# A half-size product's 544 PSUM columns as 288 + 256 side by side, in place of 272 + 272 with a hole

## The chip, the core and the metric

The kernel runs on one core of a Trainium2 chip. The metric is the device time of one execution in microseconds (us), the median of several runs. A core has TensorE for matrix products (its results go to PSUM, 128 partitions by 8 banks of 512 fp32 columns each), VectorE (DVE), ScalarE (ACT) and GpSimd (POOL) for elementwise work, SyncE (SP), which issues the transfers here, and SBUF as working memory.

## What is computed

Two layers of a mixer are applied to 1024 prompt rows and 64 sample rows, 1088 rows of width 1024. Each layer begins with one wide projection; the rest (a gated convolution, a chunked retention, two output projections and a merge) is built from its columns:

```python
h = rmsnorm(x, g)
p = h @ w_in                      # (1088, 1024) @ (1024, 9216)
hc, b, c, z_a, q, k, v, z_r, g_a, g_r = jnp.split(p, split_at, axis=-1)
a = ((b * conv(c * hc)) * silu(z_a)) @ w_a
r = (head_norm(retention(q, k, v)) * silu(z_r)) @ w_r
x = x + (sigmoid(g_a) * a + sigmoid(g_r) * r) @ w_o
```

## The kernel before

Activations lie transposed, features on the partitions and the 1088 rows of `x` as columns (`COLS`). An fp32 product is made of three products of split operands, high by high, high by low and low by high.

The wide projection is done in pairs of output tiles (`PAIRS`, 34 for each layer, 68 in all). A pair is a block product that is computed with seven half-size products (`M1` to `M7`) in place of eight: the 1024 features are cut in two halves, the 1088 columns in two halves of `HALF` = 544, and the two output tiles of the pair are the third cut. The weight operands of the seven products are quadrants of the pair's weights or sums of them. POOL makes the sums (`sA`, `sB`, L702 to L717), ACT the high parts (`s_hi`, L828), POOL and DVE the low parts (`s_lo`, L691 and L1166). The operands on the side of the activations (`t_hi`, `t_lo`) are made once for each layer; each is a tile of 4 rows of 544 columns in every partition.

`product` (L1602 to L1611) issues one half-size product: 4 slices `k` of the contraction, 3 split terms `t`, and 2 pieces `p` of the 544 columns, 24 matmuls, each with its own weight load just ahead of it. 7 products by 24 by 68 pairs are 11,424 matmuls, all recorded under L1608. The seven products go to four regions of PSUM. A region is two neighbouring banks, `r` and `r + 1`; each piece fills columns 0 to 271 (`PART` = 272) of one bank, and columns 272 to 511 of both banks stay free. `region(r)` (L258) gives the two pieces to the readers as a view with a step of 512 columns between them, and `parts` (L261) cuts a contiguous row of 544 in SBUF in the same way.

Two readers empty the regions. `take` (ACT, L831 to L838) copies a region to `snap` after M1, M5, M6 and M7; `combine` (DVE, L1168 to L1178) adds a region to a `snap` and writes half of an output tile `E` after M2, M3, M7 and M4. That is four of each in a pair, 272 of each in all. `pair` (L1613) holds the waits of TensorE: for the low parts of the next weight operand (`s_low_pool`, `s_low_dve`), for `snapped` before a region that was copied out is written again, and for `combined` before a region that was added out is written again. The order of the seven products is written out by hand, M1, M2, M5, M6, M3, M7, M4, and each engine's program is in the order of the code.

Other matmuls of the kernel, with other widths: `row_tile` (L1650) cuts 1088 columns in 364, 364 and 360; `out_unit` (L1871) at the end cuts them in 384, 384 and 320; the retention (L1657 to L1659, L1738 to L1740) uses 256 columns; transposes (L1670, L1688, L1754) use 128.

Of the kernel before, what the change touches and what calls it, by code (L numbers as in the profile page):

```python
# [7 lines left out]
ALU = mybir.AluOpType  # L8
ACT = mybir.ActivationFunctionType
# [13 lines left out]
BANK = 512  # L23
HALF = COLS // 2
PART = HALF // 2
THIRD = 364
LAST = COLS - 2 * THIRD
EPS = 1e-6
# [42 lines left out]
def pair_buffers(n):  # L71

    kind, m = PAIRS[n]
    if kind in "AVK" or (kind == "G" and m % 2 == 1):
        return 0, 1
    return 2, 3
# [38 lines left out]
def build(nc, x_prompt, x_sample, state_conv, state_ret, norm_g, w_in, conv_w, w_a, w_r, w_o, final_g,  # L115
          rope_c, head_c, ident_c, y_prompt, y_sample, conv_p, ret_p, conv_s, ret_s, x_keep):
    with ExitStack() as ctx:
# [10 lines left out]
        def place(name, shape, dtype, offset=None):  # L128
            n = 2 if dtype == BF16 else 4
            for s in shape[1:]:  # L130
                n *= s
            if offset is None:
                offset = at[0]
                at[0] += (n + 31) // 32 * 32
            return nc.alloc_sbuf_tensor_at(name, shape, dtype, offset=base + offset)
# [51 lines left out]
        snap = [place(f"snap{i}", [P, HALF], F32) for i in range(4)]  # L187
# [64 lines left out]
        ps = ctx.enter_context(nc.psum_tensor("ps", [P, 8, BANK], F32))  # L252
        psf = ps[:, :, :].rearrange("p b n -> p (b n)")

        def slot(s):
            return ps[:, 3 * s:3 * s + 3, 0:THIRD]

        def region(r):  # L258
            return ps[:, r:r + 2, 0:PART]

        def parts(a):  # L261
            return a.rearrange("p (c n) -> p c n", n=PART)

        def slot_pieces(s):

            return ((ps[:, 3 * s:3 * s + 2, 0:THIRD], lambda a: a[:, 0:2 * THIRD].rearrange("p (c n) -> p c n", c=2)),
                    (ps[:, 3 * s + 2, 0:LAST], lambda a: a[:, 2 * THIRD:COLS]))

# [22 lines left out]
        def sem(name):  # L291
            return ctx.enter_context(nc.semaphore(name))
# [16 lines left out]
        product_done, snapped, combined = sem("product_done"), sem("snapped"), sem("combined")  # L309
# [45 lines left out]
        def chunk_cols(c):  # L355
            return (c * CHUNK, CHUNK) if c < NCH else (SAMP, DEC)
# [5 lines left out]
        def late_part(p):  # L362

            return (0, EARLY_COLS) if p == 0 else (EARLY_COLS, COLS)
# [389 lines left out]
        def _(act):  # L754
# [7 lines left out]
            do = nc.scalar.activation  # L762
# [12 lines left out]
            for c in range(NCH - 1):  # L775
                square_rows(c)
                if c % 2 == 0:
                    act.wait_ge(rows_turned, c + 1)
                    a, n = chunk_cols(c)
# [51 lines left out]
            def take(l, n, i):  # L831
                g = l * NP + n
                act.wait_ge(product_done, 7 * g + (M1, M5, M6, M7)[i] + 1)
                if g:
                    act.wait_ge(combined, 4 * (g - 1) + (1, 3, 2, 4)[i])
                if n == 0:
                    act.wait_ge(t_added, 16 * (l + 1))
                do(parts(snap[i][:, :]), region((0, 4, 0, 0)[i]), ACT.Copy).then_inc(snapped, 1)  # L838

            def swap(l, n, j):  # L840

# [80 lines left out]
            for l in range(LAYERS):  # L922
# [27 lines left out]
                for n in range(NP):  # L950
                    more = n + 1 < NP
                    if n and PAIRS[n - 1][0] != "A":
                        finish(l, n - 1)
                    take(l, n, 0)
                    if more:
                        high_w(l, n + 1, M1)
                    if n and PAIRS[n - 1][0] == "A":
                        finish(l, n - 1)
                    if more:
                        high_w(l, n + 1, M2)  # L960
                    take(l, n, 1)
                    if more:
                        high_w(l, n + 1, M5)
                    take(l, n, 2)
                    if more:
                        high_w(l, n + 1, M6)
                        high_w(l, n + 1, M3)
                    else:
                        high_prod(l, 0)
                        high_prod(l, 1)  # L970
                    if PAIRS[n][0] == "K":
                        swap(l, n, 0)
                    take(l, n, 3)
                    if more:
                        high_w(l, n + 1, M7)
                        high_w(l, n + 1, M4)
                    else:
                        high_prod(l, 2)
                        high_prod(l, 3)
# [81 lines left out]
            for i in range(2 * KT):  # L1061
                p, m = divmod(i, KT)
                a, b = late_part(p)
# [17 lines left out]
        def _(dve):  # L1081
            V_ = nc.vector
            tt, stt = V_.tensor_tensor, V_.scalar_tensor_tensor
# [12 lines left out]
            for c in (1, 3, 5, 7, NCH):  # L1096
                dve.wait_ge(rows_turned, c + 1)
                a, n = chunk_cols(c)
                b = 3 * BANK * (c % 2)
# [48 lines left out]
            def gate_first(l, i):  # L1148
# [8 lines left out]
                b0, b3 = G_BANKS[j][0], G_BANKS[j][3]  # L1157
                tt(parts(XB[j][:, 0:3 * PART]), ps[:, b0:b0 + 3, 0:PART], parts(rs[:, 0:3 * PART]), ALU.mult)
                i = tt(XB[j][:, 3 * PART:COLS], ps[:, b3, 0:PART], rs[:, 3 * PART:COLS], ALU.mult)
                i.then_inc(g_scaled, 1)  # L1160
# [7 lines left out]
            def combine(l, n, q):  # L1168

                g = l * NP + n  # L1170
                b = pair_buffers(n)[(0, 0, 1, 1)[q]]
                dve.wait_ge(product_done, 7 * g + (M2, M3, M7, M4)[q] + 1)
                dve.wait_ge(snapped, 4 * g + (1, 3, 4, 4)[q])
                dve.wait_ge(e_stored[b], 16 * (l * STORES[b] + STORES_BEFORE[n][b]))
                dve.wait_ge(out_dve, l * DVE_OUTS[NP] + DVE_OUTS[n])
                out = E[b][:, 0:HALF] if q in (0, 3) else E[b][:, HALF:COLS]
                psum, kept_part = region((2, 4, 0, 6)[q]), parts(snap[(0, 2, 1, 3)[q]][:, :])
                tt(parts(out), psum, kept_part, ALU.add).then_inc(combined, 1)  # L1178

            def tap(w, back):  # L1180
                for out, u, n in ((0, 2, SEQ), (SAMP, 2 + U_SAMP, DEC)):
# [134 lines left out]
            for l in range(LAYERS):  # L1316
# [126 lines left out]
                for m in range(KT):  # L1443
                    dve.wait_ge(unit_done, l * NU + U_R + m + 1)
                    dve.wait_ge(gr_loaded[m % 2], 16 * (l * (KT // 2) + m // 2 + 1))
                    for psum, cols in slot_pieces(m % 2):
                        i = tt(cols(XB[m % 2]), psum, cols(XB[m % 2]), ALU.mult)
# [10 lines left out]
                for m in range(KT):  # L1458
# [3 lines left out]
                    for psum, cols in slot_pieces(m % 2):  # L1462
                        i = tt(cols(xm), psum, cols(xm), ALU.add)
# [39 lines left out]
            for i in range(2 * KT):  # L1503
                p, m = divmod(i, KT)
                a, b = late_part(p)
# [30 lines left out]
        def _(pe):  # L1536
            mm, turn = nc.tensor.matmul, nc.tensor.transpose
# [4 lines left out]
            for c in range(NCH + 1):  # L1542
# [3 lines left out]
                _, n = chunk_cols(c)  # L1546
                src = x_rows[:, c, :] if c < NCH else X1[0:DEC, 0:D]
                for k in range(KT):
                    a = 3 * BANK * (c % 2) + k * n
                    i = turn(psf[:, a:a + n], src[:, k * P:(k + 1) * P], I[0:n, 0:n])  # L1550
# [23 lines left out]
            def gate_unit(l, i_):  # L1574
# [9 lines left out]
                for k in range(KT):  # L1584
# [7 lines left out]
                    for t, (w, part) in enumerate(((w_hi, t_hi), (w_lo, t_hi), (w_hi, t_lo))):  # L1592
                        if i_ == 0 and t == 2:
                            pe.wait_ge(act_ready, l * KT + k + 1)
                        for blk in range(4):
                            src = part[(left, right)[blk // 2]]
                            i = mm(ps[:, G_BANKS[j][blk], 0:PART], w[u % 2][:, k * P:(k + 1) * P],  # L1597
                                   src[:, k % 4, (blk % 2) * PART:(blk % 2 + 1) * PART],
                                   start=(k == 0 and t == 0), stop=(k == KT - 1 and t == 2))
                i.then_inc(unit_done, 1)  # L1600

            def product(l, n, j):  # L1602

                r, operand = REGION[j], (B11, B21, T1_, T2_, B22, T3_, T4_)[j]
                for k in range(4):
                    for t, (s, b) in enumerate(((s_hi, t_hi), (s_hi, t_lo), (s_lo, t_hi))):
                        for p in range(2):
                            i = mm(ps[:, r + p, 0:PART], s[j][:, k, :], b[operand][:, k, p * PART:(p + 1) * PART],  # L1608
                                   start=(FRESH[j] and k == 0 and t == 0), stop=(k == 3 and t == 2),
                                   skip_group_check=True)  # L1610
                i.then_inc(product_done, 1)  # L1611
# [31 lines left out]
            def row_tile(u, slot_, k, tiles, split, count):  # L1643

                hi, lo = tiles[k][0], tiles[k][1]
                for t, (w, b) in enumerate(((w_hi, hi), (w_lo, hi), (w_hi, lo))):
                    if t == 2:
                        pe.wait_ge(split, count)
                    for c, cn in enumerate((THIRD, THIRD, LAST)):
                        i = mm(ps[:, 3 * slot_ + c, 0:cn], w[u % 2][:, k * P:(k + 1) * P], b[:, c * THIRD:c * THIRD + cn],  # L1650
                               start=(k == 0 and t == 0), stop=(k == KT - 1 and t == 2))
# [105 lines left out]
            for l in range(LAYERS):  # L1757
# [7 lines left out]
                for h in range(HEADS):  # L1765
                    hn = l * HEADS + h
                    for step in range(2 * KT):
                        m, k = 2 * h + step // KT, step % KT
# [209 lines left out]
```

## Time and profile before

| what | us |
|---|---|
| median of 3 runs | 2302.34 (2302.29 to 2303.24) |
| span of the profiled execution, first to last instruction | 2300.6 |
| what lies around that span, against the median | 1.7 |
| TensorE busy with matmuls in the profiled execution | 2280.7 |

The span is cut in stages. The two stretches in which only the half-size products run on TensorE begin at 85.15 us and 1215.49 us of the span, one for each layer, and last 706.81 us each. In a row of a chain, "x5640" means that so many matmuls follow one another without any other instruction ending later; dividing the time by the count gives the spacing from one matmul's start to the next one's. A matmul's own duration in a row (288 ns for 272 columns) is longer than this spacing, because matmuls overlap; it is no price.

### The profile page before, as it was taken

How to read it: one execution, taken by the hardware profiler on the slowest of the kernel's cores; microseconds unless marked ns; L12 is line 12 of the kernel's file. 1: busy time of each engine (PE TensorE's matmuls, PEld its weight loads, DVE VectorE, ACT ScalarE, POOL GpSimd, SP SyncE). 2: the span in 40 equal slices, each digit the busy share in tenths (PEclk: the TensorE clock that was granted, in tenths of full speed). 3: DMA queues.
4: the chain of work that ended last, by engine and by line, in shares of the span. 5: the costliest groups of instructions: out<-in, count | busy, mean ns of one | idle time of the engine just before them, and what ended most of it. 6: DMA issues, size and time to landing. Idle time of an engine off the chain costs nothing.

```text
span 2300.6 us, 40644 instructions
## 1 busy us (share of the span) xinstructions
PE 2280.7 (99%) x17005; PEld 2259.3 (98%) x17005; DVE 1377.4 (60%) x1486; ACT 870.0 (38%) x1366; POOL 903.3 (39%) x603
## 2 busy tenths in 40 slices
PE   8999999999999999999999999999999999999998
PEld 7999999999999999999999999999999999999998
DVE  6776777556663565643476776774566536556434
ACT  6433333344444444322233333334334444333133
POOL 3555665566555300000047556554655651000000
PEclk9999999999999999999999999999999999999999
DMA  8222122234333565554452222223343326656444
GB/s 300 85 75 65 48 75 66 78 122 133 128 103 113 200 214 193 184 168 124 134 172 75 66 61 62 66 66 111 128 133 108 103 95 229 223 193 207 124 151 133
DMA packets 260519, 294.06 MB, mean 128 GB/s; under 512 B 9032, under 2 KB 218224, under 8 KB 260336
## 3 DMA queue, kind: packets, MB, share of 16 engines
q1 hardware_dynamic: 260176, 291.40, 39.0%
q8 instruction: 135, 2.21, 0.4%
q14 instruction: 48, 0.39, 0.1%
q10 hardware_dynamic: 160, 0.05, 0.0%
HBM read 206.84 MB, written 84.57 MB: 127 GB/s over the span
## 4 chain that ended last, share of the span: by engine, by line
PE 94%; issue 2%; POOL 1%; DVE 1%; DMA 1%; ACT 0%; SPq 0%; DVEq 0%; POOLq 0%; ACTq 0%
PE ps L1608 61%; PE ps L1650 21%; PE ps L1871 3%; PE ps L1597 2%; PE ps L1659 1%; PE ps L1657 1%; PE ps L1658 1%; PE ps L1754 1%; PE ps L1699 1%; PE ps L1688 1%; DMA w_raw<-in_w_in_dram 1%; POOL s_lo L691 0%; DVE t_lo L1145 0%; PE ps L1670 0%; PE ps L1738 0%
## 5 line engine op out<-in xcount | busy, mean ns | idle before, releaser
L1608 PE MATMUL ps<-t_hi,s_lo 128*128 128x272 f32 x3808 | 788.1, 288 | 0.0
L1608 PE MATMUL ps<-t_hi,s_hi 128*128 128x272 f32 x3808 | 787.4, 288 | 0.5 <-ACT snap L838 0.5
L1608 PE MATMUL ps<-t_lo,s_hi 128*128 128x272 f32 x3808 | 785.0, 288 | 0.0
L1608 PEld LDWEIGHTS ps<-t_hi,s_hi 128*128 128x128 f32 x3808 | 598.8, 188 | 0.9 <-issue 0.9
L1608 PEld LDWEIGHTS ps<-t_lo,s_hi 128*128 128x128 f32 x3808 | 598.5, 189 | 0.0
L1608 PEld LDWEIGHTS ps<-t_hi,s_lo 128*128 128x128 f32 x3808 | 594.4, 189 | 0.0
L1178 DVE TENSOR_TENSOR e<-ps,snap 128x544 f32<-128x544 f32 x272 | 195.9, 723 | 518.6 <-PE ps L1608 390.3
L691 POOL TENSOR_TENSOR s_lo<-w_pair,s_hi 128x512 fp32r<-128x512 f32 x136 | 230.1, 1692 | 322.2 <-ACT s_hi L828 322.2
L838 ACT ACTIVATE snap<-ps 128x544 f32<-128x544 f32 x272 | 169.2, 622 | 433.6 <-PE ps L1608 433.2
L828 ACT ACTIVATE s_hi<-w_pair 128x512 fp32r<-128x512 f32 x204 | 127.6, 628 | 169.2 <-PE ps L1608 167.2
L702 POOL TENSOR_TENSOR sA<-w_pair 128x512 f32<-128x512 f32 x68 | 89.3, 1313 | 220.1 <-DVE s_lo L1166 220.1
L725 POOL TENSOR_TENSOR power<-means,neg_half 128x4 f32<-128x4 f32 (+1 forms) x24 | 22.5, 938 | 326.5 <-DVE means L1274 326.5
L828 ACT ACTIVATE s_hi<-sA 128x512 fp32r<-128x512 f32 x136 | 85.3, 627 | 139.3 <-PE ps L1608 74.5
L882 ACT ACTIVATE w_hi<-w_raw 128x1024 fp32r<-128x1024 f32 x52 | 55.2, 1061 | 200.9 <-PE ps L1650 73.5
L680 POOL TENSOR_TENSOR w_hi<-w_raw,zero 128x1024 fp32r<-128x1024 f32 x12 | 23.3, 1946 | 258.3 <-PE ps L1650 178.6
L705 POOL TENSOR_TENSOR sB<-sA,w_pair 128x512 f32<-128x512 f32 x68 | 113.6, 1670 | 0.0
L714 POOL TENSOR_TENSOR sA<-w_pair,sB 128x512 f32<-128x512 f32 x68 | 109.0, 1603 | 5.3
L691 POOL TENSOR_TENSOR s_lo<-sA,s_hi 128x512 fp32r<-128x512 f32 x68 | 96.2, 1415 | 36.5 <-ACT s_hi L828 36.5
L1182 DVE SCALAR_TENSOR_TENSOR X<-U,par,X 128x1024 f32<-128x1024 f32 x64 | 95.4, 1531 | 13.8 <-ACT X L856 13.3
L691 POOL TENSOR_TENSOR s_lo<-sB,s_hi 128x512 fp32r<-128x512 f32 x68 | 96.3, 1416 | 8.1 <-ACT s_hi L828 8.0
L717 POOL TENSOR_TENSOR sB<-w_pair 128x512 f32<-128x512 f32 x68 | 94.4, 1388 | 5.3
L1650 PE MATMUL ps<-prod_hi,w_hi 128*128 128x364 f32 (+1 forms) x384 | 89.2, 341 | 0.0
(242 smaller groups left out, 3722.7 us busy)
## 6 DMA issues: line engine op xcount, KB each, us to landing
w_pair<-in_w_in_dram SPq DMA_DIRECT2D x136, 512.0 KB, 5.1
w_raw<-in_w_o_dram SPq DMA_DIRECT2D x24, 512.0 KB, 5.1
xs<-x_keep SPq DMA_DIRECT2D x16, 544.0 KB, 6.3
prod_keep<-e SPq DMA_DIRECT2D x16, 544.0 KB, 2.7
v_keep<-e SPq DMA_DIRECT2D x16, 544.0 KB, 7.0
z_keep<-e SPq DMA_DIRECT2D x16, 544.0 KB, 3.7
prod_raw<-prod_keep SPq DMA_DIRECT2D x16, 544.0 KB, 6.2
vT<-v_keep SPq DMA_DIRECT2D x16, 544.0 KB, 7.5
```

Of the source, the lines that this page charges most:

```text
L691: tt(s_lo[j][:, :, :], src, s_hi[j][:, :, :].bitcast(F32), ALU.subtract).then_inc(s_low_pool, 1)
L702: tt(sA[:, :, :], quadrant(l, n, 1, 0), quadrant(l, n, 1, 1), ALU.add).then_inc(s_added, 1)
L705: tt(sB[:, :, :], sA[:, :, :], quadrant(l, n, 0, 0), ALU.subtract).then_inc(s_added, 1)
L714: tt(sA[:, :, :], quadrant(l, n, 0, 1), sB[:, :, :], ALU.subtract).then_inc(s_added, 1)
L717: tt(sB[:, :, :], quadrant(l, n, 0, 0), quadrant(l, n, 1, 0), ALU.subtract).then_inc(s_added, 1)
L828: do(s_hi[j][:, :, :], a, ACT.Copy).then_inc(s_high, 1)
L838: do(parts(snap[i][:, :]), region((0, 4, 0, 0)[i]), ACT.Copy).then_inc(snapped, 1)
L1178: tt(parts(out), psum, kept_part, ALU.add).then_inc(combined, 1)
L1182: i = stt(X1[:, out:out + n], U[:, u - back:u - back + n], par[:, w:w + 1], X1[:, out:out + n], ALU.mult, ALU.add)
L1608: i = mm(ps[:, r + p, 0:PART], s[j][:, k, :], b[operand][:, k, p * PART:(p + 1) * PART], start=(FRESH[j] and k == 0 and t == 0), stop=(k = ...
L1650: i = mm(ps[:, 3 * slot_ + c, 0:cn], w[u % 2][:, k * P:(k + 1) * P], b[:, c * THIRD:c * THIRD + cn], start=(k == 0 and t == 0), stop=(k == ...
L1871: j = mm(ps[:, b, 0:n], w[u % 2][:, k * P:(k + 1) * P], src[:, a:a + n], start=(k == 0 and t == 0), stop=(k == KT - 1 and t == 2))
```

## The change

A constant `WIDE` = 288 is added. `region(r)` becomes one contiguous row of 544 columns that crosses the border of banks `r` and `r + 1`: it starts 288 columns ahead of the border, at column 224 of bank `r`, and ends at column 255 of bank `r + 1`. `product` issues the two pieces as 288 and 256 columns, so that each matmul stays in one bank. The second piece of the moving operand thus starts at column 288 of a `t` row in place of 272. `take` and `combine` read one row and no longer cut `snap` and `E` in parts. Sums, waits and tiles stay as they were.

```diff
+WIDE = 288
 ...
         def region(r):
-            return ps[:, r:r + 2, 0:PART]
+            a = (r + 1) * BANK - WIDE
+            return psf[:, a:a + HALF]
 ...
-                do(parts(snap[i][:, :]), region((0, 4, 0, 0)[i]), ACT.Copy).then_inc(snapped, 1)
+                do(snap[i][:, :], region((0, 4, 0, 0)[i]), ACT.Copy).then_inc(snapped, 1)
 ...
-                psum, kept_part = region((2, 4, 0, 6)[q]), parts(snap[(0, 2, 1, 3)[q]][:, :])
-                tt(parts(out), psum, kept_part, ALU.add).then_inc(combined, 1)
+                psum, kept_part = region((2, 4, 0, 6)[q]), snap[(0, 2, 1, 3)[q]][:, :]
+                tt(out, psum, kept_part, ALU.add).then_inc(combined, 1)
 ...
-                        for p in range(2):
-                            i = mm(ps[:, r + p, 0:PART], s[j][:, k, :], b[operand][:, k, p * PART:(p + 1) * PART],
+                        for at_, n in ((0, WIDE), (WIDE, HALF - WIDE)):
+                            i = mm(region(r)[:, at_:at_ + n], s[j][:, k, :], b[operand][:, k, at_:at_ + n],
```

No instruction is added, removed or moved on any engine; on ACT, DVE, POOL and SP the rows of the programs read as before, and on TensorE the shapes differ. Here is TensorE's program before at the end of one product and the start of the next (`s_hi_131` and `s_lo_138` are the high and low weight operand of the one, `s_hi_132` and `s_lo_139` of the next; "x2" are the two pieces):

```order
L1608 MATMUL ps<-t_hi,s_hi_131 128x272 x2
L1608 MATMUL ps<-t_lo,s_hi_131 128x272 x2
L1608 MATMUL ps<-t_hi,s_lo_138 128x272 x2
L1608 MATMUL ps<-t_hi,s_hi_132 128x272 x2
L1608 MATMUL ps<-t_lo,s_hi_132 128x272 x2
L1608 MATMUL ps<-t_hi,s_lo_139 128x272 x2
```

And this is the same place now (the line is two further down):

```order
L1610 MATMUL ps<-t_hi,s_hi_131 128x288
L1610 MATMUL ps<-t_hi,s_hi_131 128x256
L1610 MATMUL ps<-t_lo,s_hi_131 128x288
L1610 MATMUL ps<-t_lo,s_hi_131 128x256
L1610 MATMUL ps<-t_hi,s_lo_138 128x288
L1610 MATMUL ps<-t_hi,s_lo_138 128x256
L1610 MATMUL ps<-t_hi,s_hi_132 128x288
L1610 MATMUL ps<-t_hi,s_hi_132 128x256
L1610 MATMUL ps<-t_lo,s_hi_132 128x288
L1610 MATMUL ps<-t_lo,s_hi_132 128x256
```

The order of the operands is the same; only the widths alternate now.

## Rows read from the trace of the kernel before

**Rows 1.** Page, parts 1 and 2: TensorE's busy time, and its granted clock in 40 slices.

```profile
PE 2280.7 (99%) x17005; PEld 2259.3 (98%) x17005; DVE 1377.4 (60%) x1486; ACT 870.0 (38%) x1366; POOL 903.3 (39%) x603
...
PEclk9999999999999999999999999999999999999999
```

**Rows 2.** Chain, whole span: start us, us, what; the stretches of half-size products.

```profile
85.15 706.81 PE ps L1608 x5640
...
1215.49 706.81 PE ps L1608 x5640
```

**Rows 3.** Busy time by stretch, the same two: us, PE, PEld, DVE, ACT, POOL, clock, DMA.

```profile
85.15:791.96 706.81, 706.81 (x5641) 706.81 (x5642) 438.68 (x439) 274.12 (x428) 405.58 (x268) 1.00 0.30 96
1215.49:1922.30 706.81, 706.81 (x5641) 706.81 (x5642) 439.16 (x439) 274.10 (x428) 405.53 (x268) 1.00 0.31 96
```

**Rows 4.** Waits of TensorE: us in total, times, longest us.

```profile
PE ps L1597 <- POOL w_lo L682: 2.8, 1, 2.8
...
PE ps L1608 <- ACT snap L838: 0.5, 2, 0.3
```

**Rows 5.** Chain in 200 to 700 us, within the first stretch of products: 272 columns.

```profile
199.90 500.23 PE ps L1608 x3993
```

**Rows 6.** Groups by form: matmuls of products, then evictions: busy us, mean ns, idle before.

```profile
L1608 PE MATMUL ps<-t_hi,s_hi 128*128 128x272 f32 x3808 | 787.4, 288 | 0.5 <-ACT snap L838 0.5
...
L1178 DVE TENSOR_TENSOR e<-ps,snap 128x544 f32<-128x544 f32 x272 | 195.9, 723 | 518.6 <-PE ps L1608 390.3 <-ACT snap L838 122.9 <-issue 0.2
L838 ACT ACTIVATE snap<-ps 128x544 f32<-128x544 f32 x272 | 169.2, 622 | 433.6 <-PE ps L1608 433.2
```

**Rows 7.** Groups by form: evictions in one row (1024 columns) and in pieces (768, 728).

```profile
L1297 DVE TENSOR_TENSOR z<-ps,z 128x1024 f32<-128x1024 f32 x16 | 19.6, 1224 | 22.9 <-PE ps L1754 22.8
...
L993 ACT ACTIVATE V_hi<-ps 128x1024 fp32r<-128x1024 f32 x8 | 8.2, 1023 | 16.5 <-PE ps L1688 16.5
...
L1515 DVE TENSOR_TENSOR x_end<-ps,x_end 128x768 f32<-128x768 f32 x8 | 7.7, 958 | 38.6 <-PE ps L1871 38.6
...
L894 ACT ACTIVATE X<-ps 128x728 f32<-128x728 f32 x16 | 12.5, 778 | 60.2 <-PE ps L1650 60.2
```

**Rows 8.** Chain in 816.9 to 818.3 us, one matmul in each row: 256 columns.

```profile
817.07 0.12 PE ps L1657
...
818.03 0.12 PE ps L1659
818.15 0.17 PE ps L1650
```

**Rows 9.** Timeline of PE: start us, us, what; 320 columns.

```profile
2277.23 0.31 PE L1871 MATMUL ps<-m_hi,w_lo 128*128 128x320 f32 x1
...
2278.11 0.31 PE L1871 MATMUL ps<-m_hi,w_lo 128*128 128x320 f32 x1
```

**Rows 10.** Timeline of PE: 384 columns, two matmuls in a row.

```profile
2231.69 0.51 PE L1871 MATMUL ps<-m_hi,w_lo 128*128 128x384 f32 x2
...
2233.42 0.33 PE L1871 MATMUL ps<-m_hi,w_hi 128*128 128x384 f32 x1
```

**Rows 11.** Timeline of PE: 364, 364 and 360 columns, three matmuls in a row.

```profile
999.78 0.66 PE L1650 MATMUL ps<-o_hi,w_lo 128*128 128x364 f32 x3
1000.28 0.66 PE L1650 MATMUL ps<-o_lo,w_hi 128*128 128x364 f32 x3
1000.78 0.66 PE L1650 MATMUL ps<-o_hi,w_hi 128*128 128x364 f32 x3
```

**Rows 12.** Chain, whole span: eight transposes of 128 columns.

```profile
793.46 0.87 PE ps L1670 x8
```

## The prediction

> **What bounds the kernel now.** I began with the page: TensorE is busy with matmuls in 99% of the span, at full granted clock in every slice, while the next engine, DVE, is at 60% [rows 1]. A busy TensorE can still be a waiting one, so the chain comes next. In it the half-size products form one unbroken piece in each layer, 5640 matmuls in 706.81 us, the same in both layers [rows 2]; together 1413.6 of the 2300.6 us. In these stretches the clock stands at 1.00, its level of 2.4 GHz, and DVE, ACT and POOL are busy for 439, 274 and 406 of the 707 us [rows 3]. The waits then tell whether anything holds TensorE: in the products it waited for a `snap` copy twice, 0.5 us in the whole span [rows 4]. So in these stretches nothing but the spacing of the matmuls themselves sets the time. The reader is to see a stage bound by one number, nanoseconds from one matmul's start to the next, and an edit that changes the widths behind that number.
>
> That number before: 500.23 us for 3993 matmuls, 125.28 ns each [rows 5], so 250.56 ns for a pair of 272s.
>
> **The change, part by part.**
>
> *Evictions.* `combine` takes 723 ns and `take` 622 ns, 272 times each [rows 6]. Would one row be faster than two pieces? The other evictions say no. On DVE one row of 1024 columns takes 1224 ns and two pieces of 384 take 958 ns; on ACT one row of 1024 takes 1023 ns and two pieces of 364 take 778 ns [rows 7]. A line from 544 in two pieces to 1024 in one row has a slope of (1224 - 723)/480 = 1.044 ns for a column on DVE, which gives 957 ns at 768 columns, where 958 is measured, in pieces; on ACT (1023 - 622)/480 = 0.835 ns, which gives 776 ns at 728 columns, where 778 is measured, in pieces. One row and two pieces lie on one line within 2 ns, so I expect 723 and 622 ns again. The 1024-column rows cross a bank's border too, so the crossing is priced in them. Bounds: 20 ns either way would be 272 x 0.02 = 5.4 us on each engine, but not on the path: DVE idles 390 us and ACT 433 us for the products [rows 6], and TensorE waited 0.5 us for them [rows 4]. Cost and gain in the sum: 0, covered by the product that runs on other banks meanwhile (24 x 125.28 ns = 3.0 us, against evictions of 0.7). Were that cover gone, the whole 622 or 723 ns would show at each product that re-uses a region; nothing here takes it away, since the products get longer if anything.
>
> *Matmuls.* 11,424 of 272 columns become 5712 of 288 and 5712 of 256; the weight loads stay one for one. The sum of the columns is the same, so the question is what a matmul costs beyond its columns. I read the spacing for each width that the trace has, and take off the columns at 2.4 GHz:
>
> - 256 columns: nine matmuls from 817.07 to 818.15 us [rows 8], 120.0 ns; less 106.7 leaves 13.3.
> - 320 columns: six from 2277.23 to 2278.11 [rows 9], 146.7 ns; less 133.3 leaves 13.3.
> - 384 columns: ten from 2231.69 to 2233.42 [rows 10], 173 ns; less 160 leaves 13.
> - 364, 364, 360: six from 999.78 to 1000.78 [rows 11], 166.7 ns on average; less 151.1 leaves 15.6.
> - 272 columns: 125.28 [rows 5]; less 113.3 leaves 11.9.
>
> So 256, 320 and 384 lie on one straight line, columns plus 13.3 ns, and 272 lies 1.4 ns under it; the line would give 126.7 there. The 256 now has a row of its own: 120.0. The 288 has none; its neighbours bound it. Below: the 272's extra, 120.0 + 11.9 = 131.9 ns. Above: that of the uneven thirds, 120.0 + 15.6 = 135.6. On the line it takes 133.3, half way between the 256 and the 320. I take the line, because 288 starts and ends, like 256, 320 and 384 and unlike 272 and 364, on a multiple of 32 columns, and three rows out of three of that kind are on it.
>
> A pair then takes 133.3 + 120.0 = 253.3 ns, 2.78 more than 250.56. Over the 2 x 5640 matmuls of the two stretches, 5640 pairs: 5640 x 2.78 = +15.7 us. The other 72 pairs of pieces run in the lead-in of each layer among waits for POOL, and are worth 0.2 us at most; left out. With the bounds of the 288 the sum goes from 5640 x (251.9 - 250.56) = +7.6 us to 5640 x (255.6 - 250.56) = +28.4 us.
>
> What else could take these us up? Behind each stretch TensorE goes straight into `row_tile`, without a wait [rows 2, 4], so the lengthening is passed on in full. The span becomes 2300.6 + 15.7 = 2316.3 us; the median lies 1.7 us above the span, so 2302.34 + 15.7 = 2318.0 us.
>
> **The rivals.**
>
> *The sum of columns is what counts: no change.* If the 11.9 ns of the 272s belongs to this loop (its operands, its alternation of two banks) and not to the width, a 288 takes 131.9 and a 256 takes 118.6 ns, a pair 250.56 again, and the time stays at 2302.3 us. For it: the stretch repeats to 0.01 us in both layers [rows 2], so its spacing is a fixed property of something. Against: the 256s of the retention sit at 120.0, not 118.6. It decides where the mean extra of the two new widths falls under 12.4 ns: a pair is then under 251.4 and the rise under 5640 x 0.82 = 4.6 us. [...]
>
> *The short matmul runs nearer to the pace of the weight loads: faster.* Eight transposes of 128 columns, each with its weight load, take 0.87 us [rows 12], 109 ns each, so a load and a small matmul can follow at that. If a 256 behind a 288 ran half way between 120.0 and 109, at 114.5, a pair would take 247.8, 5640 x -2.76 = -15.5 us: 2286.8 us. Against: 256s in a row, with nothing ahead to wait for, stay at 120.0 [rows 8].
>
> *The new starts cost more: slower still.* A piece now starts at column 288 of a `t` row and at column 224 of a bank. Where starts are uneven, in the thirds, the extra is 15.6 ns [rows 11]. With that on both pieces a pair takes 226.7 + 31.2 = 257.9, 5640 x 7.3 = +41 us: 2343 us. Against: 288 and 224 are multiples of 32, while 364 and 728 aren't.
>
> *The change does not do what it says* has no price of its own: if the evictions keep their 723 and 622 ns, as I expect, one row has brought nothing, and the sum above is unchanged.
>
> **How the numbers follow.** The line of the three widths gets 0.59, no change 0.24, faster 0.10, slower still 0.07. The likeliest is the line: 2318.0 us, a rise of 0.68%. About 0.2%, 4.6 us, is what a measurement of this kernel can tell from no change. The forecast's own range is 2310 to 2322 us: down to the lower bound of the 288 (+7.6 us, 2309.9), and up by 0.7 ns for a pair, about what the hundredths of a us in [rows 8 to 10] leave open; the upper bound of the 288 comes from the uneven thirds and is counted with "slower still". The range for 8 in 10 has to reach down over "no change" (0.59 + 0.24 = 0.83): from 2299 to 2322 us; the two ends, faster and slower still, are left out. Faster by over 0.2%: 0.10. Within 0.2%: 0.24. Slower by over 0.2%: 0.59 + 0.07 = 0.66.
>
> **What would show each step.** In the changed kernel the two stretches of products should last 706.8 + 7.8 = 714.7 us each, with the rest of the span as it was; the matmuls' starts should alternate by 133 and 120 ns. `combine` and `take` should read 723 and 622 ns within 10. TensorE's waits for `snap` should stay under 1 us. The prediction is wrong if the stretches keep 706.8 us (the columns alone count), if they get shorter (the extra falls with the new widths), or if TensorE waits within them.

## The result and the profile after

The changed kernel takes 2287.07 us, the median of 4 runs (2286.49 to 2288.06), against 2302.45 us before (2302.29 to 2303.24). The ratio is 0.9933 with a 95% interval of 0.9922 to 0.9945: faster by 15.4 us, where 15.7 us slower was forecast.

The page of the changed kernel, part 1, is the line to hold against [rows 1]; TensorE is still busy throughout, for 15.8 us less:

```profile
PE 2264.9 (99%) x17005; PEld 2243.5 (98%) x17005; DVE 1381.9 (60%) x1486; ACT 869.7 (38%) x1366; POOL 904.7 (40%) x603
```

The chain of the changed kernel (start us, us, what), as in [rows 2], shows the two stretches of half-size products:

```profile
86.10 699.02 PE ps L1610 x5640
...
1208.60 699.16 PE ps L1610 x5640
```

Each is still one unbroken piece of 5640 matmuls, now 7.79 and 7.65 us shorter than 706.81. The sum, 15.4 us, is the difference of the medians. (The two profiled executions differ by 14.4 us, 2300.6 against 2286.2, because the first stretch begins 0.95 us later in the second, at 86.10 in place of 85.15 us.) The chain in 200 to 700 us gives the spacing without the stretch's edges, as in [rows 5]:

```profile
199.88 500.14 PE ps L1610 x4037
```

That is 123.89 ns a matmul, 247.78 for a pair of 288 and 256, against 125.28 and 250.56. The busy time by stretch, as in [rows 3], has the clock at 1.00 on both sides, so no clock has been won:

```profile
86.10:785.12 699.02, 699.02 (x5641) 699.02 (x5642) 441.06 (x439) 274.07 (x428) 406.50 (x268) 1.00 0.31 97
1208.60:1907.76 699.16, 699.16 (x5641) 699.09 (x5642) 440.03 (x439) 273.54 (x428) 406.42 (x268) 1.00 0.31 97
```

The evictions, which are the copies and additions that empty PSUM (groups by form, as in [rows 6]), and TensorE's wait for them, as in [rows 4]:

```profile
L1180 DVE TENSOR_TENSOR e<-ps,snap 128x544 f32<-128x544 f32 x272 | 195.7, 722 | 498.2 <-PE ps L1610 379.1 <-ACT snap L840 114.7 <-issue 0.2
L840 ACT ACTIVATE snap<-ps 128x544 f32<-128x544 f32 x272 | 168.7, 620 | 417.1 <-PE ps L1610 416.7
```

```profile
PE ps L1610 <- ACT snap L840: 0.6, 2, 0.3
```

722 and 620 ns in one row, 723 and 622 in two pieces, and a wait of 0.6 us in all: reading one row has brought nothing that counts.

So the gain is all in what a matmul costs beyond its columns. From the matmuls' start times, the 288s follow at 130.4 ns on average and the 256s at 117.4, which leaves 10.4 and 10.7 ns beyond the columns; the 272s had 11.9, and the forecast's line 13.3.

### The profile page after: what moved, and what is told of

Same layout as the page of the kernel before. It is cut to its first block, busy times and chain, and to the rows that moved or that the text cites. A ratio compares the mean times of both kernels' runs of the same rounds, so it can differ in the third digit from the quotient of the medians.

```text
span 2286.2 us, 40644 instructions
## 1 busy us (share of the span) xinstructions
PE 2264.9 (99%) x17005; PEld 2243.5 (98%) x17005; DVE 1381.9 (60%) x1486; ACT 869.7 (38%) x1366; POOL 904.7 (40%) x603
## 4 chain that ended last, share of the span: by engine, by line
PE 94%; issue 2%; DVE 1%; POOL 1%; ACT 1%; DMA 0%; DVEq 0%; ACTq 0%; POOLq 0%
PE ps L1610 61%; PE ps L1652 21%; PE ps L1873 3%; PE ps L1599 2%; PE ps L1661 1%; PE ps L1659 1%; PE ps L1660 1%; PE ps L1756 1%; PE ps L1701 1%; PE ps L1690 1%; POOL s_lo L693 0%; DVE t_lo L1147 0%; PE ps L1672 0%; PE ps L1740 0%; PE ps L1742 0%
## 5 line engine op out<-in xcount | busy, mean ns | idle before, releaser
L1610 PE MATMUL ps<-t_lo,s_hi 128*128 128x288 f32 x3808 | 783.7, 287 | 0.0
L1610 PE MATMUL ps<-t_hi,s_lo 128*128 128x288 f32 x3808 | 780.4, 286 | 0.0
L1610 PE MATMUL ps<-t_hi,s_hi 128*128 128x288 f32 x3808 | 775.5, 285 | 0.6 <-ACT snap L840 0.6
L1610 PEld LDWEIGHTS ps<-t_hi,s_hi 128*128 128x128 f32 x3808 | 581.2, 188 | 1.1 <-issue 1.0
L1610 PEld LDWEIGHTS ps<-t_hi,s_lo 128*128 128x128 f32 x3808 | 581.7, 188 | 0.0
L1610 PEld LDWEIGHTS ps<-t_lo,s_hi 128*128 128x128 f32 x3808 | 579.7, 188 | 0.0
```

Source lines behind the costliest of these rows:

```text
L1610: i = mm(region(r)[:, at_:at_ + n], s[j][:, k, :], b[operand][:, k, at_:at_ + n], start=(FRESH[j] and k == 0 and t == 0), stop=(k == 3 and ...
```

## Experiments: the widths, the PSUM row, or the addresses

In what follows the spacing is that of the stretch, its time divided by 5640. Each row shown is from the chain of the kernel named: start us, us, what, the first of the two stretches. Except for e11 and e16 each kernel ran once; the weight lies on the stretch, which in kernels with the same addresses modulo 256 bytes repeats to 0.04 us. "Starts" are the bytes at which the two pieces begin in a row of the moving operand, which is the one streamed past the weights. The rows are 2176 bytes apart from one slice `k` to the next, 128 bytes modulo 256; the weights of the slices are 512 bytes apart.

**The PSUM row alone.** The contiguous row and the one-row evictions stay, the widths go back:

```diff
-WIDE = 288
+WIDE = 272
```

> Of the change this keeps the contiguous PSUM row and the one-row evictions, and goes back to 272 + 272 columns (the row starts at column 240 of a bank). Theory PLACE (the place in PSUM or the evictions brought the gain): spacing as after the change, 123.9 ns for a matmul, stretches of 699 us, some 2287 us in all. Theory WIDTH (the split of the columns, by the widths or by the start of the second piece, brought it): spacing as before, 125.3 ns, stretches of 706.8 us, some 2302 us.

```profile
85.63 706.81 PE ps L1610 x5640
```

2302.88 us, and to the hundredth the stretch of before. A contiguous row across the border of the banks, and the evictions in one row, have no part in it. What is left of the change is the split of the columns.

**The same widths in the other order.**

```diff
-WIDE = 288
+WIDE = 256
```

> The contiguous row as 256 + 288 columns: the same two widths, the other order, so the second piece starts at column 256 of a row of the moving operand (1024 bytes) in place of 288 (1152 bytes). Theory WIDTHS ALONE (a 288 costs 130.4 and a 256 costs 117.4 ns, wherever they start): 123.9 ns on average, stretches of 699 us. Theory START (the start address of a moving piece against that of the weights sets what a matmul costs beyond its columns): another mean spacing, off 123.9 by 0.5 ns or more, stretches off 699 by 3 us or more, of unknown sign; 126.7 ns and 714.5 us where the line of the other stages (columns plus 13.3 ns) holds.

```profile
85.83 703.68 PE ps L1610 x5640
```

2296.87 us, 124.77 ns: less than half of the gain. The two widths are the same as after the change; the order differs, and with it the second start (1024 in place of 1152 bytes). So a width doesn't have a price of its own. The second start alone is moved in e9 below.

**Only the weights moved.** Nothing about the matmuls changes but the place of the ring of split weights:

```diff
+        at[0] += 64
         ring = at[0]
```

> The changed kernel with the ring that holds the split weights moved up by 64 bytes in every partition; widths, starts of the moving pieces and PSUM are as after the change. Theory START (moving reads and weight loads meet in SBUF, and what counts is where the one starts against the other): the spacing moves off 123.9 ns by 0.3 or more, and the pattern of the single spacings (131, 119, 129, 119 ...) changes. Theories WIDTHS ALONE and PLACE: 123.9 ns, the same pattern, stretches of 699 us.

```profile
84.76 708.35 PE ps L1611 x5640
```

2305.15 us, 125.59 ns. A move of the weights by 64 bytes takes away the whole gain and more: theory START holds, WIDTHS ALONE and PLACE fall. The tiles laid out behind the ring move along, among them some that ACT, DVE and POOL use. They aren't the cause: by the start times the 24 spacings of a product repeat within 2 ns through the first stretch, here as after the change, whatever these engines are doing. In the same trace the other loops moved too. This is the timeline of PE (start us, us, what) in the loop of 384 columns, whose weights lie in the same ring:

```profile
2190.15 0.52 PE L1874 MATMUL ps<-m_hi,w_hi 128*128 128x384 f32 x2
2190.50 0.52 PE L1874 MATMUL ps<-m_hi,w_lo 128*128 128x384 f32 x2
2190.86 0.52 PE L1874 MATMUL ps<-m_lo,w_hi 128*128 128x384 f32 x2
2191.21 0.52 PE L1874 MATMUL ps<-m_hi,w_hi 128*128 128x384 f32 x2
```

Six matmuls in 1.06 us are 176.7 ns, where the kernel before has 173 [rows 10]. So one of the three points on the forecast's line moves when only an address moves.

**256 twice.** Columns 256 to 287 left out:

```diff
-for at_, n in ((0, WIDE), (WIDE, HALF - WIDE)):
-    i = mm(region(r)[:, at_:at_ + n], ...
+for to, at_, n in ((32, 0, 256), (288, 288, 256)):
+    i = mm(region(r)[:, to:to + n], ...
```

> Both pieces are 256 columns wide, from columns 0 and 288 of the moving rows (columns 256 to 287 are left out of the product; the readers take 32 old columns in their place). Theory LOOP (a 256 costs 117.4 ns in this loop whatever its neighbour): 5640 x 117.4 = 662 us for a stretch. Theory LINE (a matmul costs its columns plus 13.3 ns, and only the alternation of two widths brought it down): 120.0 ns, 677 us. Theory PACE (a 256 can go down towards the pace of the weight loads, 109 ns, only where a longer matmul stands before it): 120 ns or more too.

Here the chain in 200 to 700 us, since TensorE begins to wait later in the stretch:

```profile
199.98 273.46 PE ps L1610 x2300
...
473.46 0.64 ACT snap L840
```

The kernel takes 2236.00 us, with 512 of the 544 columns. 118.9 ns is neither LOOP's 117.4 nor LINE's 120.0. It leaves PACE without support as well, since a 256 goes under 120 with no longer matmul ahead of it. Beside the question, the rows show where the cover of the evictions ends: at 119 ns a matmul, TensorE waits for ACT and DVE in a pair with DVE's rotary work (L1249 to L1252).

## Experiments: how far the addresses reach

**272 + 272 with the weights at 64 bytes.** The edits of e1 and e3 together.

> The pieces of 272 + 272 (touching) with the weight ring moved up by 64 bytes. With 288 + 256 that move took the mean spacing from 123.9 to 125.6 ns. Theory START (where a moving read starts against the weight load sets the extra, for any widths): the spacing leaves 125.3 ns by 0.3 or more, by a sign not known ahead. Rival ONLY UNEQUAL (only alternating widths feel the weights' place): 125.3 ns and stretches of 706.5 us.

```profile
86.09 705.24 PE ps L1611 x5640
```

2300.25 us, 125.04 ns. The change of 0.28 ns is just short of the 0.3 that START had asked for, but 1.57 us in a stretch that otherwise repeats to 0.04 us is no chance, so ONLY UNEQUAL falls: the old widths feel the weights' place as well, but less, and the other way.

**The weights at 128, 256 and 512 bytes**, with 288 + 256. Small tiles of those sizes are placed ahead of the ring in place of behind it, as here for 128:

```diff
+conv_keep = place("conv_keep", [P, 4 * KT], F32)
 ring = at[0]
 ...
-conv_keep = place("conv_keep", [P, 4 * KT], F32)
```

> 288 + 256 with the weight ring moved up by 128 bytes. Theory START: neither 123.9 (no move) nor, most likely, 125.6 ns (64 bytes); the pieces start at multiples of 128 bytes, so the four slices of a product change places among themselves and the mean stays nearer to 123.9 than at 64 bytes: 123.5 to 124.5. Rival PARITY (only an odd multiple of 64 bytes hurts): 123.9 exactly.

> 288 + 256 with the weight ring moved up by 256 bytes. Theory START with a period of 512 bytes (the length of a weight load in a partition): as at 128, a spacing of its own in 123.3 to 124.5 ns; with a period of 256 bytes: 123.9 ns, the pattern of single spacings as after the change.

> A control: the weight ring moved up by 512 bytes, the length of one weight load in a partition. Theory START with a period of 512 bytes or a divisor of it: 123.9 ns and the same pattern of single spacings as after the change, stretches of 699 us. If the spacing changes, the period is longer, or moving tiles by any distance matters through something else.

```profile
85.39 698.98 PE ps L1610 x5640
```

```profile
84.90 698.98 PE ps L1610 x5640
```

```profile
85.06 698.98 PE ps L1610 x5640
```

In this order 2285.95, 2286.66 and 2286.64 us, and one stretch of 698.98 us to the hundredth. The mean alone fits START and PARITY alike, so the single spacings have to tell. These are the first 12 of one product (two slices of six matmuls, ns from start to start, worked out of the traces' start times; a ns more or less from product to product):

```
after the change  131 119 129 118 128 119 | 126 113 135 117 134 117
weights + 128     126 113 135 117 134 118 | 131 119 129 118 128 119
weights + 256     131 119 129 118 128 119 | 126 113 135 117 134 117
weights + 512     131 119 129 118 128 119 | 126 113 135 117 134 118
```

By 256 or 512 bytes nothing changes; by 128 bytes the slices change places, which is what the rows' own step of 128 bytes modulo 256 does from one slice to the next. The period is 256 bytes. That what counts is the distance between rows and weights, and not the place of the one or the other, is tested by e15 below.

**32 bytes.**

```diff
+        at[0] += 32
         ring = at[0]
```

> 288 + 256 with the weight ring moved up by 32 bytes. If the addresses count in blocks of 64 bytes, 32 bytes either change nothing (123.9 ns) or as much as 64 bytes (125.6 ns). If they count finer, a number of its own.

```profile
85.40 708.37 PE ps L1611 x5640
```

2303.33 us, 125.60 ns, the same mean as with 64 bytes, by another pattern of single spacings. In the products 32 and 64 bytes thus cost the same; elsewhere they don't act alike. The loop of 384 and 320 columns has a piece of 408 matmuls, nearly all of 384, in the chain of the changed kernel, of e3 (64 bytes), e6 (128 bytes) and e10 (32 bytes), in this order:

```profile
2172.36 70.10 PE ps L1873 x408
```

```profile
2188.19 71.36 PE ps L1874 x408
```

```profile
2169.24 71.11 PE ps L1873 x408
```

```profile
2187.65 70.09 PE ps L1874 x408
```

There 32 bytes cost nothing, and 128 bytes, which cost the products nothing, cost 1.01 us. Each loop has its own answer.

**Everything together by 64 bytes**, the weights with the rows:

```diff
-base = (nc.sbuf_base + 63) // 64 * 64
+base = (nc.sbuf_base + 63) // 64 * 64 + 64
```

> The changed kernel with every tile of SBUF moved up by 64 bytes together. Theory RELATIVE (moving rows against weights): 123.9 ns, the same pattern, 699 us, and the other stages as after the change. Theory ABSOLUTE (weights or rows off a boundary of 128 bytes cost): as with the weights alone moved by 64, 125.6 ns and 708 us.

```profile
85.32 698.98 PE ps L1610 x5640
```

2287.08 us and the pattern after the change, spacing by spacing, within 1 ns. Moved together with the rows, the weights can start at 64 bytes without cost: RELATIVE holds, ABSOLUTE falls.

## Experiments: the start of the second piece against its width

Three kernels move the second start alone; they take some columns twice and leave others out, which does not change the number of columns. Their edit is that of e4 with other numbers: (0, 288) and (256, 256) as first column and width in e9, (0, 272) and (224, 272) in e13, (0, 288) and (272, 256) in e14.

> 288 columns from column 0 and 256 columns from column 256 (1024 bytes) of the moving rows, in the order, widths and PSUM places of the change: only the second piece's start moves from 1152 to 1024 bytes, so the product is not the right one (columns 256 to 287 go in twice, 512 to 543 are left out). Theory START (moving start against weights' start, modulo 256 bytes): off 123.9 ns; both pieces of a slice then start alike, as they do with 256 first, which took 124.7 ns: 124.3 to 125.5 ns, a stretch of 701 to 708 us. Theory WIDTHS ALONE: 123.9 ns, 699 us.

> Old widths at the change's distance of starts: 272 columns from column 0 and 272 from column 224 (896 bytes, 128 modulo 256), so columns 224 to 271 go in twice and 496 to 543 are left out. Theory STARTS ALONE: the extra of the change, 10.6 ns, on 113.3: 123.9 ns, 699 us for a stretch. Theory WIDTHS TOO (a width off a multiple of 32 columns loses it): 125.0 ns or more, 705 us or more.

> New widths at the old distance of starts: 288 columns from column 0 and 256 from column 272 (1088 bytes, 64 modulo 256), so columns 272 to 287 go in twice and 528 to 543 are left out. Theory STARTS ALONE: the extra of 272 + 272, 11.9 ns: 125.3 ns, 706.5 us. Theory WIDTHS ALONE: 123.9 ns, 699 us.

```profile
85.02 706.28 PE ps L1610 x5640
```

```profile
85.72 711.48 PE ps L1610 x5640
```

```profile
85.87 708.38 PE ps L1610 x5640
```

A fourth has other widths, all columns taken once, `WIDE = 304`:

> 304 + 240 columns, starts at 0 and 1216 bytes (192 modulo 256). Theory START: a spacing of its own. Theory LESS IS MORE UNEQUAL (the further the widths are apart the cheaper): under 123.9 ns. A 240 streams 100 ns and can't go below the 109 ns of a weight load with a small matmul, so the pair is at least 236; taken from the 288 + 256 at 64 bytes, which also has starts off by odd multiples of 64 bytes: about 125.6 ns, 708 us.

```profile
85.84 711.50 PE ps L1610 x5640
```

2301.29, 2312.45, 2306.29 and 2312.51 us. e9 differs from the changed kernel in nothing but the second start, and lies in START's range (124.3 to 125.5 ns); WIDTHS ALONE falls again. e12 falls outside both its theories' numbers: LESS IS MORE UNEQUAL asked for less than 123.9 ns, and the estimate was 125.6. With the kernel before and after and e2, ns for a matmul by widths and by the second start modulo 256 bytes:

| widths | 0 | 64 | 128 | 192 |
|---|---|---|---|---|
| 272 + 272 | | 125.32 (before) | 126.15 (e13) | |
| 288 + 256 | 125.23 (e9) | 125.60 (e14) | 123.94 (after) | |
| 256 + 288 | 124.77 (e2) | | | |
| 304 + 240 | | | | 126.15 (e12) |

My two theories for e13 and e14 were too simple, both of them. The new start with the old widths is 0.8 ns slower than before, the new widths with the old start are 0.3 ns slower, and only the two together are 1.4 ns faster. Neither part of the change has a price of its own; only the combination of starts and lengths has one.

## Experiments: another loop, and a version that beats both kernels

`row_tile` cuts 1088 columns with an extra of 15.6 ns a matmul [rows 11]. Two other cuts, on top of the change:

```diff
-THIRD = 364
+THIRD = 384
```

> The changed kernel, and row_tile's 1088 columns as 384, 384 and 320 in place of 364, 364 and 360. These widths start at 0, 1536 and 3072 bytes, multiples of 256, as the weights of that loop do; at such starts the trace has 173.3 and 146.7 ns for them, 493.3 for three against 500.0 now. 960 such triples: 6.4 us off, 2280.7 us. If the thirds' cost is not set by the starts but by the loop, no change from 2287.1.

```diff
-THIRD = 364
+THIRD = 352
```

> The changed kernel with row_tile's 1088 columns as 352, 352 and 384: starts at 0, 1408 and 2816 bytes, which are 0, 128 and 0 modulo 256. If starts 128 bytes apart bring the extra of a matmul from 15.6 ns down to 10.6 there too, three matmuls take 485 ns against 500, 960 x 15 = 14 us off 2287: 2273 us. If what the products gained is bound to their own pattern (two pieces, slices that shift by 128 bytes), no change within 3 us.

The timeline of PE in that loop, e11 first and then e16, three matmuls in a row:

```profile
1000.11 0.66 PE L1652 MATMUL ps<-o_hi,w_hi 128*128 128x384 f32 x3
...
1001.61 0.66 PE L1652 MATMUL ps<-o_hi,w_hi 128*128 128x384 f32 x3
```

```profile
1000.08 0.66 PE L1652 MATMUL ps<-o_hi,w_hi 128*128 128x352 f32 x3
...
1001.56 0.66 PE L1652 MATMUL ps<-o_hi,w_hi 128*128 128x352 f32 x3
```

384, 384 and 320 take 1.50 us for nine, 500 ns for three as before: no gain, 2286.76 us (2286.23 to 2286.9), a ratio to the kernel before of 0.9931 (0.9918 to 0.9945). And yet each of these widths follows at 173 or 147 ns where it stands among its like, also with starts at multiples of 256 bytes [rows 9, 10]. 352, 352 and 384 take 1.48 us, 493 ns: 960 x 6.7 = 6.4 us, and the kernel takes 2281.20 us (2280.81 to 2281.57, 4 runs), a ratio of 0.9906 (0.9890 to 0.9923). That is 5.9 us better than the change, and the best version here that takes every column once. Neither expectation came true, 14 us or no change within 3: the extra went from 15.6 to 13.3 ns, not to 10.6.

## Why the prediction was wrong, point by point

*What bounds the kernel:* right. The stretches are bound by the spacing of the matmuls, nothing else ends in them, and the 15.4 us are the 7.79 and 7.65 us of the two stretches, 2.74 ns for each of 5640 pairs (2.78 within 200 to 700 us, 250.56 - 247.78). That the forecast, too, had 2.78 ns for a pair, with the other sign, is chance.

*Evictions:* right, 722 and 620 ns, and no part of the path.

*Matmuls:* here it failed, at the step "256, 320 and 384 lie on one straight line" and "I take the line". The line priced the pair at 133.3 + 120.0 ns; the 288 came at 130.4, under my lower bound of 131.9, and the 256, which I took for settled by a row of its own, at 117.4. The three rows were read correctly, but a width, on a multiple of 32 columns or off it, has no price that can be carried from loop to loop. In e9 and e2 each piece starts and ends on a multiple of 32 columns, as after the change, and the extras are 11.9 and 11.4 ns; after the change it is 10.6; none is the line's 13.3. The row that spoke against the line was the 272's own, 1.4 ns under it. I took it for an exception of its width; it was the one row of the loop in question.

What the three rows of the line share is not known. By the code's tile sizes and offsets, their moving rows start level with the weights, which is to say at the same place modulo 256 bytes; in the products a quarter of the pieces did so before and half do now. The 384s do leave the line when the weights move by 64 bytes (e3). But level starts aren't enough, since the thirds of e11 have them and keep their 15.6 ns, and they aren't needed in every case. In the kernel before, by the code, two of six 256s in a part of the retention read `S_hi`, which starts 32 bytes off level. From one L1738 to the next there are six matmuls (chain in 815 to 870 us):

```profile
825.34 0.12 PE ps L1738
...
826.06 0.12 PE ps L1738
```

0.72 us for six is 120.0 ns again, though by the start times the single spacings run from 117 to 123 there.

*The rivals:* "no change" asked that the 11.9 ns belong to the loop; the loop has no number of its own either (10.6 to 12.8 in the table above). "Faster" named 2286.8 us, within 0.3 of the result, and for the wrong reason: it left the 288 on the line and let only the 256 fall, to 114.5, towards the pace of the weight loads. Measured, 288 and 256 fell about alike, 2.9 and 2.6 ns under the line. "Slower still" feared the new starts. Other cuts of this loop are indeed slower than before (e12, e13), at 2312 us and not 2343, but not by its rule: e13, whose second piece starts at column 224, a multiple of 32, is slower than e14, where it starts at 272.

*The sign:* with the extra unknown to 2 ns a matmul in either direction, 11,424 matmuls are worth 23 us either way. The range held the line and no change, and gave 0.10 to what came.

*What is shown, and what is open.* Shown: the gain is in the matmuls' spacing; it hangs on the distance between the moving operand's start and the weights', modulo 256 bytes, together with the lengths of the pieces; not on the row across the banks, the evictions, the clock or the weights' own address. The Trainium skill, TensorE: Matmul & The Clock Gate, section "Step-by-step: what each phase is for", says that loading the next weights does not steal SBUF read bandwidth from the running matmul. No row here shows a bandwidth, so these runs can't test that; what they show is time, and the weights alone, moved by 64 bytes, cost 1.65 ns a matmul. That the two reads meet in some part of SBUF is one reading, but it was only argued; no row shows a read. Open is also a rule by which a good pattern could be told from a bad one without a run.

## What to carry to other kernels

Where every matmul brings its own weight load and TensorE is the bound, don't carry the price of a width from one loop to another. Note where each piece starts against the weights modulo 256 bytes, and try two or three cuts, since they cost one constant each; no rule found here names the best one without a run. If rows of several widths fall on one line, ask what else they have in common before extending it to a loop that lacks it. An edit that moves tiles in SBUF for other reasons can move such a loop by 1%, so compare its spacing before and after.

## What the runs showed of the hardware that was not expected

The mean spacing of matmuls of 240 columns and more with a weight load each, at a granted clock of 1.00, varies from 10.4 ns beyond the columns (the 288s after the change) to 16.7 (the 384s of e3). A shift of the weights by 64 bytes is worth 1.3% of the stretch, while 256 bytes are worth nothing, to 0.04 us in 699. After the change the pattern of single spacings repeats product after product (113 to 135 ns for two widths), whatever ACT, DVE and POOL do beside it. In e9 it repeats only every third product, within 1 ns: by the start times the first spacing of a product reads 127, 131 and 137 ns in turn, though by the code the addresses modulo 256 bytes are the same in each. So the single spacing doesn't follow from the two addresses of its matmul alone. Three products are no period of the work of ACT, DVE and POOL either, which goes by the pair of seven products.
